# Recurrent mixer: places released in two parts, products and transposes issued earlier

## The diff under test

Five edits. TensorE signals the release of six places behind the first products of level 3 instead of ten, and of the other four later: three in the turn of the gated branch's second tile, one in the turn of the recurrence's first tile. The products for Z ("innovations") are issued in level 5 between its two halves instead of behind it. In the projection the turn of each tile of the recurrence's output is issued between the two column halves of the upper part instead of behind both. On VectorE the read of the second tile's output (`read_output(1)`) comes ahead of the last steps of the first tile's normalisation instead of behind them.

```diff
+                def innovations():
+                    for t in range(NT):
+                        for h in range(RW_HEADS):
+                            for e in range(2):
+                                last = mm(sco[parts[e], t, head(h)], rw_G[parts[e], t, h, 2, :], p_ab[parts[e], t, 1024 + 64 * h:1088 + 64 * h])
+                        last.then_inc(z_full, 1)
+
...
                         level_products(lin[:, t, :], rw_BT[level % 2], rw_X, t).then_inc(t1_full, 1)
+                    if level == 5:
+                        innovations()
                     for t in range(NT):
                         pe.wait_ge(t1_done, NT * (level - 1) + t + 1)
...
-                        first_values(1).then_inc(slots_used, 10)
-                for t in range(NT):
-                    for h in range(RW_HEADS):
-                        for e in range(2):
-                            last = mm(sco[parts[e], t, head(h)], rw_G[parts[e], t, h, 2, :], p_ab[parts[e], t, 1024 + 64 * h:1088 + 64 * h])
-                    last.then_inc(z_full, 1)
+                        first_values(1).then_inc(slots_used, 6)
...
-                def gated_columns(t):
-                    transposes([p_ab[:, t, 2304 + b * P:2304 + (b + 1) * P] for b in range(4)])
+                def gated_columns(t, free_slots=0):
+                    transposes([p_ab[:, t, 2304 + b * P:2304 + (b + 1) * P] for b in range(4)], free_slots)
...
                 for t in range(NT):
                     pe.wait_ge(y_read, t + 1)
-                    gated_columns(t)
+                    gated_columns(t, (0, 3)[t])
...
                     for upper in (1, 0):
-                        if t == 0 and not upper:
-                            mixed_columns(0)
-                        elif t and not upper:
-                            mixed_columns(1, 2)
                         await_transposes(1 if t == 0 and upper else 0)
                         for c in range(2):
+                            if upper and c == 1:
+                                mixed_columns(t, (1, 2)[t])
...
                     settle(V.tensor_tensor(rw_y[t], rw_y[t], gn_g, ALU.mult))
+                    yield
                     dve.wait_ge(root_done, t_root.next())
...
                 next(first)
+                read_output(1)
                 for _ in first:
                     pass
-                read_output(1)
                 for _ in finish(1):
                     pass
```

## What the kernel has to compute

```python
def step(state, inp):
    r_t, w_t, k_t, v_t, kk_t, a_t = inp
    sa = jnp.einsum('bhvk,bhk->bhv', state, -kk_t)
    state = (state * w_t[:, :, None, :]
             + sa[..., None] * (kk_t * a_t)[:, :, None, :]
             + v_t[..., None] * k_t[:, :, None, :])
    return state, jnp.einsum('bhvk,bhk->bhv', state, r_t)
...
y = _standardize(y, RW_GN_EPS).astype(p.dtype).reshape(B, S, RW_DIM) * gn_g + gn_b
bonus = jnp.sum(r_h * k_h * r_k, -1, keepdims=True) * v_h
return (y + bonus.reshape(B, S, RW_DIM)) * g
...
ya = rwkv7_mix(ps, w0, w2, a0, a2, g2, k_k, k_a, r_k, gn_g, gn_b)
yb = spatial_gating(pu, pv, ln_g, ln_b, ws, bs)
return jnp.concatenate([ya, yb], axis=-1) @ w_out
```

## Baseline

| what | before |
|---|---|
| median time of 3 runs | 2934.1 us (2932.8 to 2934.61) |
| the profiled execution: its own time | 2932.43 us |
| the profiled execution: its span | 2930.6 us |
| TensorE busy, over the span | 2594.1 us (89%) |
| mean granted clock of TensorE, over the span | 0.942 |
| mixer's output projection, first product to last | 1609.77 to 1642.16 us |
| issue of the `w_out` pieces, and of the first four `xa_wkv` pieces | from 1567.49 and from 1574.11 us |
| transfers, 1570 to 1594 us | 386 to 403 GB/s |
| transfers, 1600 to 1628 us | 0 to 3 GB/s |
| granted clock, 1560 to 1576 us, and 1594 to 1610 us | 1.00, and 0.50 |
| normalisation of tile 0 of x on VectorE behind the projection | 1626.27 to 1632.38 us |

### Profiler output for the unedited kernel

How to read it: one execution, slowest core, us unless ns; L and a number is a source line. 1 busy time by engine, 2 the same in 40 slices (tenths; PEclk the granted TensorE clock), 3 DMA queues, 4 the chain that set the end, 5 groups by cost and what they waited for, 6 DMA issues and landing times.

```text
span 2930.6 us, 36560 instructions
## 1 busy us (share of the span) xinstructions
PE 2594.1 (89%) x15534; PEld 1596.4 (54%) x15534; DVE 1193.0 (41%) x2460; ACT 393.7 (13%) x736; POOL 219.9 (8%) x218
## 2 busy tenths in 40 slices
PE   8999999999999999999998999666668999766665
PEld 4569745895559944698457664222224665222221
DVE  2667625675166744777465103001002533100111
ACT  1410002100131001300022111000000412000000
POOL 1110012000120001200011000000000310000000
PEclk9999999999999999999997999878888999888888
DMA  8344543543535435354424557999999455999998
GB/s 310 115 146 165 179 143 112 188 172 136 194 102 187 175 132 172 102 181 178 136 83 146 187 206 280 421 421 421 422 421 379 144 213 183 421 421 421 422 421 342
DMA packets 243719, 703.50 MB, mean 240 GB/s; under 512 B 18795, under 2 KB 119657, under 8 KB 195171
## 3 DMA queue, kind: packets, MB, share of 16 engines
q1 hardware_dynamic: 242256, 699.30, 63.3%
q10 hardware_dynamic: 1299, 1.83, 0.2%
HBM read 698.20 MB, written 1.05 MB: 239 GB/s over the span
## 4 chain that ended last, share of the span: by engine, by line
PE 69%; DMA 21%; SPq 3%; issue 3%; DVE 2%; ACT 1%; POOL 0%; DVEq 0%; POOLq 0%; ACTq 0%
PE lin L827 44%; PE sco L827 14%; PE trp L827 9%; DMA ring<-in_moe_w_up 4%; DMA ring<-in_moe_w_gate 4%; DMA arena<-in_moe_w_down 3%; DMA ring<-in_moe_w_down 3%; DMA spare<-in_moe_w_gate 3%; SPq L663 3%; DMA spare<-in_moe_w_down 2%; PE trp L994 1%; DMA spare<-in_moe_w_up 1%; DMA arena<-in_moe_w_gate 1%; PE trp L1082 1%; DMA ring<-in_xa_wkv 0%
## 5 line engine op out<-in xcount | busy, mean ns | idle before, releaser
L827 PE MATMUL lin<-ring,arena 128*128 128x512 f32 (+4 forms) x2244 | 825.9, 578 | 18.7 <-DMA ring<-in_moe_w_down 8.8
L827 PEld LDWEIGHTS lin<-ring,arena 128*128 128x128 f32 (+1 forms) x2244 | 359.5, 177 | 396.4 <-issue 379.7
L827 PE MATMUL sco<-ring,arena 128*32 128x512 f32 (+2 forms) x1380 | 308.4, 812 | 170.9 <-DMA ring<-in_moe_w_up 52.3
L827 PE MATMUL lin<-arena 128*128 128x128 f32 (+9 forms) x2984 | 356.4, 355 | 28.8 <-DMA arena<-in_moe_w_down 11.2
L827 PE MATMUL sco<-arena 128*32 128x512 f32 (+7 forms) x1832 | 304.8, 457 | 72.9 <-DMA ring<-in_moe_w_gate 26.3
L3350 DVE TENSOR_TENSOR arena<-arena,sco 128x512 f32<-128x512 f32 x16 | 11.0, 688 | 723.7 <-PE sco L827 723.7
L827 PEld LDWEIGHTS lin<-arena 128*128 128x128 f32 (+4 forms) x2984 | 227.0, 162 | 124.1 <-issue 103.8
L827 PEld LDWEIGHTS sco<-ring,arena 128*32 128x32 f32 (+1 forms) x1380 | 84.5, 150 | 339.5 <-issue 337.3
L827 PEld LDWEIGHTS sco<-arena 128*32 128x32 f32 (+4 forms) x1832 | 142.2, 164 | 190.3 <-issue 185.5
L2502 POOL TENSOR_TENSOR roots<-roots 128x1 f32<-128x1 f32 (+2 forms) x42 | 59.7, 1423 | 2332.7 <-DVE roots L2613 2302.7
L827 PE MATMUL lin<-arena,ring 128*128 128x128 f32 (+2 forms) x1672 | 226.6, 301 | 0.0
(11 more groups left out here) (337 smaller groups left out, 2285.0 us busy)
## 6 DMA issues: line engine op xcount, KB each, us to landing
ring<-in_w_gate_up SPq DMA_DIRECT2D x88, 1024.0 KB, 5.4
ring<-in_moe_w_up SPq DMA_DIRECT2D x87, 1024.0 KB, 26.7
ring<-in_moe_w_gate SPq DMA_DIRECT2D x75, 1024.0 KB, 27.0
arena<-in_moe_w_down SPq DMA_DIRECT2D x57, 1024.0 KB, 27.0
ring<-in_moe_w_down SPq DMA_DIRECT2D x53, 1024.0 KB, 27.3
ring<-in_w_down SPq DMA_DIRECT2D x44, 1024.0 KB, 5.3
arena<-in_moe_w_gate SPq DMA_DIRECT2D x40, 1024.0 KB, 23.0
arena<-in_moe_w_up SPq DMA_DIRECT2D x31, 1024.0 KB, 27.0
```

The source lines that it names most:

```text
L827: return nc.tensor.matmul(o, lhsT, rhs, start=start, stop=stop, skip_group_check=not one_group)
```

## Forecast, written ahead of the run

TensorE was taken to set the end between 1546 and 1644 us. Terms 2.2 + 1.4 + 2.2 - 1.0 + 1.0 gave about 5.8 us, taken as 6: 2928.1 us predicted, range 2923 to 2932.

## Measured

The kernel needs nearly the same time, 0.45% less.

The kernel after took 2920.7 us (median of 5 runs, 2920.01 to 2923.01), the kernel before beside it 2934.33 us (5 runs, 2932.8 to 2935.7). The ratio is 0.9955, with a 95% interval of 0.9943 to 0.9967: 13.6 us by the medians, and by the interval between 10 and 17.

The account below looks back on a forecast made before the run.

Parts of the forecast that it names:

- The clock: In the recurrence: with one stop less, TensorE's clock should stay at 2.4 GHz a little longer, 1 us or so gained.
- The stops: TensorE's two stops beside transfers: the first stays; the second, at 1588 us, goes, 2.8 us at full effect, counted 2.2.
- The read of tile 1: Before the second turn: the earlier read lets it start about 1606.7 instead of 1608.87 us, 2.2 us saved.
- The turns: In the projection: four products issued behind each turn remove two waits of 0.69 us for ScalarE, about 1.4 us.
- The products for Z: Between XT's last product and its use: VectorE's subtraction of 0.69 us with its latency becomes a wait, 1.0 us lost.
- The loads held back: The four loads held back go into an idle stretch from 1607 us and are in time.
- That the saving passes on whole: Between 1546 and 1644 us TensorE sets the end, and the later expert transfers start when it releases places.
- That the stops are late instructions: TensorE's stops of 2.81 and 2.79 us, beside transfers at 386 GB/s, were read as late instructions.

## Afterwards

### Why the prediction was too small: the price of the clock

The prediction was 2928.1 us, range 2923 to 2932; measured were 2920.7 us. The direction and most steps hold, but the one on the clock failed: its term of the sum, 1 us, measured about 5.5 us.

The main cause of the measured gain is that TensorE no longer stands still for 2.8 us at 1588 us, so that its clock stays at 2.4 GHz. Releasing ten places of the ring of weights at once again, in the kernel after, brought the stop back (3.24 us) and the granted clock down to 0.50 until the projection, and gave back 8.3 of the 13.6 us (2928.44 us). A standstill of 2.17 us put in at nearly the same place without any transfer (by idle copies on ScalarE, 2927.45 us) did almost the same: 7.3 us lost, some 5 of them beyond the wait itself. With two such copies instead of five TensorE did not have to stand, and the kernel took 2921.74 us, with the clock at 1.00.

- The clock (predicted: with one stop less it stays at 2.4 GHz a little longer, 1 us or so): this is the step that failed. Behind the stop, at 0.50 to 0.58, the recurrence took TensorE 14.70 us; at 1.00 it took 10.69: 4.0 us. The second turn (transpose) at full clock gives 0.45 us (1.11 to 0.66), and the projection's first sixteen records, 7.92 us before, need 6.9 us: 1.0 more. About 5.5 us in all. The profile of before had the number to see it: a granted clock of 0.50 from 1594 to 1610 us, with TensorE marked busy up to 1606.9 us. I took the low clock for a feature of the recurrence, and so for something that would return within moments, as it had behind the first stop (back at 1.00 by 1585 us). Here it was the trace of one stop: with the stop gone the clock stayed at 1.00 through the same products, although TensorE now even waits 0.2 to 0.3 us for other engines several times among them.
- The stops (predicted: the second goes, counted at 2.2 us; the first stays): the second shrank from 2.79 to 0.50 us, 2.3 us. The six loads ended near 1587 us, 3 us later than predicted, in an execution that ran 1.8 us late. The first stop also shrank, from 2.81 to 1.84 us, which was not expected; the packet of TensorE's instructions behind which it ended (see the last paragraph of this part) started 7.3 us after the first touched instruction instead of 8.8. It is not clear why. With ten places again in the kernel after it was 1.84 us too, and in the kernels traced it was 1.84 to 2.07 us except where neither the places nor the products for Z were touched (2.48 and 2.81 us).
- The read of tile 1, the second tile's output, by VectorE ahead of the first tile's last steps (predicted 2.2 us): from the recurrence's last product to the first of the projection 4.13 us became 1.48, of which 0.45 is the clock. 2.2 us, as said. With ten places again, where the clock was low, it became 1.96 us, 2.17 less. The second turn could not start at 1606.7 us, though, as the prediction had it: the first one runs until 1606.9 us in before.
- The turns (transposes of the recurrence's output) ahead of four products of the projection (predicted 1.4 us): two waits of 0.68 us are gone, and 0.5 us more at the restarts behind them.
- The products for Z (predicted 1.0 us lost): the wait is there, 0.93 us in the profile, but with those products put back behind level 5 the kernel took 2920.05 us, the same. A late block of instructions falls into the wait, and costs 1.06 us there when the wait is gone.
- The loads held back (predicted: in time): yes. They run from 1601 to 1612 us at 387 to 403 GB/s, and TensorE is busy beside them.
- That the saving passes on whole (predicted): yes, the stage ends 11.46 us earlier and the span is 11.2 us shorter.

The sum predicted 5.8 us, and the stage became 13.3 us shorter in the profiles. Of the 7.5 us between them 4.5 are the clock behind the second stop; 2.5 lie ahead of the end of that stop, in the shorter first stop and the quicker products around it; 0.5 are the restarts in the projection. The 2.5 us belong to one trace of before against one of after, and no run isolates them.

The parts don't add up to their sum. The places alone, released in two parts in the kernel before, gave 5.5 us: the faster recurrence then ran into VectorE, which read tile 1 only at 1604.30 us, TensorE stood again, and the clock fell in front of the projection (0.50, the first sixteen records 8.01 us). With the other edits in place the same edit is worth 8.3 us. The earlier read and the turns alone gave 7.2 us with a wide scatter (2923.64 to 2930.34 us), twice their two waits. In the profiled execution, the fastest of that kernel, the clock returned to 1.00 inside the recurrence in spite of a stop of 2.96 us; what decides whether it returns was not found.

That the stops are late instructions was only a reading in the prediction; the traces bear it out. The stops stand at steps of some 250 instructions, and each of the 19 in the eight kernels traced ends 1.20 to 1.52 us behind the end of a 16 KB instruction packet. Beside the transfers those packets start 6.1 to 6.8 us apart (once 7.5), without them 3.4 to 4.1, and TensorE needs one every 3.7 us at full clock. Why they start late beside the transfers stays open, and another order of the same transfers was not tried.

### What to carry to other kernels

Price a standstill of TensorE by the granted clock behind it, not by its own length: if the windows after a stop show 0.50 over a stretch of small products, the stop may cost what those products lose, 4.0 us on 10.7 here. Before releasing many places of a ring at once, look at what TensorE executes meanwhile: small products use up a 16 KB packet of instructions in 3.7 us, the packets come late beside the transfers, and the weights that come into the places may not be needed for another 70 us, as here. When one engine gets faster in a chain, look at once for the next engine that makes it stand; its wait can cost the clock again.

### What the runs showed of the hardware that was not expected

- A standstill of 2.17 us, on a semaphore and with no transfer running (a stop of 0.50 us had ended 0.9 us ahead of it), was enough to bring TensorE from 2.4 to 1.2 GHz, and the small products behind it, with TensorE marked busy, did not bring it back in the 12 us that they took. Behind the first stop of after, 1.84 us, the clock fell as well (0.73 and 0.70 from 1579 to 1585 us). Stops of 0.5 to 0.8 us near 1589 us left it at 2.4 GHz.
- Whether small products bring the clock back differs in one and the same trace, and the cause was not found. In before, 64x64 products behind the first stop (2.81 us) had it at 1.00 by 1585 us; behind the second (2.79 us) it stayed at 0.50 from 1594 to 1610 us. With the read and the turns alone it was back by 1598 us, behind a stop of 2.96 us. The Trainium skill, page "TensorE: Matmul & The Clock Gate", section "What's actually happening", states that the slow state is the default and that activity releases it. The projection agrees: its 128x512 products bring the clock back (0.50 at 1604 to 1608 us, 0.89 at 1608 to 1612 us in the kernel with the standstill put in). The recurrence of before, marked busy at 0.50 for over 10 us, does not show it.
- With 385 to 403 GB/s of transfers in flight, TensorE stood 1.8 to 3.2 us in the middle of its products, with nothing to wait for that the profile shows, and went on 1.2 to 1.5 us behind the end of a 16 KB instruction packet; with next to no transfers (1546 to 1567 us, 4 GB/s) it never did.
